# Turning the second token tile with a diagonal on TensorE, and moving gate, mean and split work ahead of four stages

## The chip, the core and the metric

The kernel runs on one core of a Trainium2 chip. A core has a matrix engine (TensorE, PE in the profile, with PEld for its weight loads), a vector engine (VectorE, DVE), a scalar engine (ScalarE, ACT), GpSimd (POOL) and SyncE (SP); the last two mostly issue transfers here. The metric is the device time of one execution in microseconds (us), the median of several runs.

## The reference

Two blocks of two layers each run one after the other on one sequence of 256 tokens of width 1024, in float32. In the first block each of the four sublayers is a "sandwich" that a vector c modulates; in the second it is a plain residual.

```python
def modulation(c, w, b):
    return jnp.split(jax.nn.silu(c) @ w + b, 3, axis=-1)
def sandwich(x, mod, g_pre, g_post, fn):
    shift, scale, gate = mod
    h = rms_norm(x, g_pre) * (1.0 + scale[:, None]) + shift[:, None]
    return x + gate[:, None] * rms_norm(fn(h), g_post)
...
# first block: layer 0 = (pooling + gated linear recurrence mixer, swiglu), layer 1 = (dilated attention, swiglu)
        x = sandwich(x, modulation(c, ada_w[layer, 0], ada_b[layer, 0]), norm_pre[layer, 0], norm_post[layer, 0], mixer)
        x = sandwich(x, modulation(c, ada_w[layer, 1], ada_b[layer, 1]), norm_pre[layer, 1], norm_post[layer, 1], ffn)
...
# second block: layer 0 = retention + window attention, layer 1 = axial attention, each followed by
        h = rms_norm_2(x, norm_mlp[layer])
        x = x + jnp.square(jax.nn.relu(h @ w_mlp_up[layer])) @ w_mlp_down[layer]
```

## The kernel before

The whole program is written out by hand: each engine has its own instruction list, executed in order, and the lists meet only at counting semaphores. No scheduler moves anything. The 256 tokens are two tiles of 128 (`tt` = 0 and 1).

**Products.** Every product with a weight matrix is done in three: SP loads a piece of the weights into a ring of six buffers (`raw`), ACT rounds it to the fp32r format (`whi`), DVE subtracts to get the rest (`wlo`, the function `split`), and PE adds up whi by high, whi by low and wlo by high part of the activations (`hboth`, `hidhi`, `hidlo`). So each DVE split that comes late can stop PE. Small helper products (`mm` on two float32 operands) are issued as two instructions each, so that `x32` in a row is 16 products; `sum_cols`, `sum_gate` and `keep_warm` are of that kind, and all of PE's helpers share one line, 2133.

**Modulation.** silu(c) @ ada_w is added up on DVE: `ada_item` multiplies the slice k (of eight) of a block of 512 columns by silu(c) (`sc`) and adds it to `acc_a` or `acc_b`. POOL's queue brings the slices into `ada_ring`, two halves of four slices. A half is loaded again when its four adds are counted in `ada_step`. PE sums over the partitions by products with `ones`: `sum_cols` for shift and scale, `sum_gate` for the gate. `mod_cols` (DVE) makes the columns `shcol` and `scol` of them; `gate_add` adds the gate's bias, `gate_gain` the gain `norm_post` (buffers `gg`, `grow`). POOL's `bias_row` and `gain_row` load them.

**Turns.** Between two sublayers lies a turn j (0 to 7), the place of this change. y is the sublayer's output in four PSUM banks. ACT's `norms` squares y and the new x and takes the roots; DVE's `renew(j)` gates y (`gate_y`), adds it to x (`update_x`), takes means (`mean_y`, `mean_x`) and scales x by its inverse root into `xn` (`scaled_x`); PE's `turn(j)` transposes xn into PSUM (16 transposes of 128x128), after some products with the identity that `keep_warm` issues; `pre(j)` scales and shifts what was turned and splits it into the next sublayer's `hboth`. Turn 0 takes its xn from ACT.

**Stages in time.** The order is: start and turn 0; `hyb` (with the recurrent stage); turn 1; the feed-forward stage `ffn0`, `swiglu` with modulation sums for later sublayers inside; turn 2; dilated attention; turn 3; `ffn1`, `swiglu_summed`; turn 4; retention and window attention; turn 5; first MLP; turn 6; axial attention; turn 7; second MLP. `tables(LN_EXP)` loads ACT's function table for the roots.

The part of DVE's list around turn 1 and PE's wait inside a turn:

```python
            ada_part(acc_a, 5, 512 * 5, 1)
            mod_gate(0, 2)
            for q in range(4, 6):
                split(2 * FIRST["hyb_out"] + 4 + q)
            renew(1, 0)
            pre(1)
```

## Time and profile before

| | us |
|---|---|
| median of 3 runs (lowest, highest) | 1292.19 (1290.12, 1294.44) |
| the profiled execution, its own time | 1292.33 |
| its span, first to last instruction | 1290.5 |
| PE busy | 1260.3 (98% of the span) |
| DVE busy | 930.7 (72%) |
| ACT busy | 719.0 (56%) |
| POOL busy | 49.6 (4%) |

Busy times are unions of an engine's instructions and lie beside each other. A busy PE need not be a fast one: the profile has beside it the clock that was granted to it, as a share of the full one (mean over the span 0.987). The start of an instruction in the timeline is counted from the start of the span.

### The profile page before, as it was taken

To read this page: it belongs to the slowest core of one execution; us is meant where nothing else is said; L and a number is where in the kernel's file an instruction comes from. 1 tells how busy PE (TensorE), PEld (TensorE's weight loads), DVE (VectorE), ACT (ScalarE), POOL (GpSimd) and SP (SyncE) were. 2 spreads that over 40 slices of the span, in tenths; PEclk is the share of its full clock that TensorE was granted. 3 is DMA by queue.
4 is the path that set the end of the run, shared out by engine and by line. 5 is a ranking of instruction groups with operands and counts; after the bars stand their busy time and mean duration, and the time that the engine had idled before them with its cause. 6 is when DMAs were issued, how large, how long until landed. Compare 5 with 4: busy or idle time off the path is not lost.

```text
span 1290.5 us, 20785 instructions
## 1 busy us (share of the span) xinstructions
PE 1260.3 (98%) x8012; PEld 1141.3 (88%) x8012; DVE 930.7 (72%) x1194; ACT 719.0 (56%) x1070; POOL 49.6 (4%) x76
## 2 busy tenths in 40 slices
PE   8999899999999999999999999999999999999999
PEld 6988799999899878999989899888888888788887
DVE  6779978887799658766676676566666677666665
ACT  3576554444644557444457764665555667655554
POOL 0100000000011000000001000000000000000000
PEclk7899999999899999999999999999999999999999
DMA  9995969996599833655656544455665542456640
GB/s 350 347 328 198 346 228 324 329 334 218 212 347 360 268 85 111 215 197 195 199 191 193 171 149 152 131 176 191 209 206 196 196 147 98 133 191 205 212 166 33
DMA packets 147357, 275.47 MB, mean 213 GB/s; under 512 B 4727, under 2 KB 85391, under 8 KB 147160
## 3 DMA queue, kind: packets, MB, share of 16 engines
q1 hardware_dynamic: 132176, 220.21, 50.6%
q0 software_dynamic: 13872, 52.05, 11.9%
q10 hardware_dynamic: 1240, 2.26, 0.5%
q8 instruction: 47, 0.77, 0.2%
q14 instruction: 22, 0.18, 0.0%
HBM read 273.40 MB, written 1.10 MB: 213 GB/s over the span
## 4 chain that ended last, share of the span: by engine, by line
PE 82%; DVE 9%; DMA 4%; ACT 3%; issue 2%; ACTq 0%; DVEq 0%
PE ps L2133 80%; DVE wlo L1280 3%; DMA ada_ring<-in_ada_w 3%; DVE acc_a L1293 2%; PE ps L2289 1%; ACT whi L532 1%; PE ps L2547 1%; DMA voh<-in_voh 1%; DVE h L1373 0%; DVE hboth L1448 0%; DVE x L1382 0%; ACT h L642 0%; DVE xn L1396 0%; ACT hboth L648 0%; ACT xn L589 0%
## 5 line engine op out<-in xcount | busy, mean ns | idle before, releaser
L1280 DVE TENSOR_TENSOR wlo<-raw,whi 128x1024 fp32r<-128x1024 f32 x400 | 483.3, 1222 | 233.8 <-ACT whi L532 233.3
L532 ACT CAST whi<-raw 128x1024 fp32r<-128x1024 f32 x400 | 416.7, 1049 | 413.3 <-PE ps L2133 401.3
L2133 PE MATMUL ps<-hboth,whi 128*128 128x256 f32 (+1 forms) x2720 | 605.2, 311 | 2.8 <-DVE wlo L1280 1.4
L2133 PE MATMUL ps<-hboth,wlo 128*128 128x256 f32 x1792 | 491.6, 274 | 5.6 <-DVE tmp L1567 4.1
L2133 PEld LDWEIGHTS ps<-hboth,whi 128*128 128x128 f32 x2720 | 447.2, 191 | 32.2 <-issue 6.5
L2133 PEld LDWEIGHTS ps<-hboth,wlo 128*128 128x128 f32 x1792 | 344.0, 192 | 8.5 <-DVE tmp L1567 4.7
L2133 PE MATMUL ps<-whi,hidhi 128*128 128x512 f32 x432 | 164.2, 380 | 0.0
L2133 PE MATMUL ps<-whi,hidlo 128*128 128x512 f32 x432 | 163.8, 379 | 0.0
L2133 PE MATMUL ps<-wlo,hidhi 128*128 128x512 f32 x432 | 163.8, 379 | 0.0
L2133 PE MATMUL ps<-whi,hboth 128*128 128x512 f32 (+1 forms) x512 | 156.1, 376 | 2.6 <-ACT att1o L858 0.8
L2133 PEld LDWEIGHTS ps<-whi,hboth 128*128 128x128 f32 x512 | 95.8, 190 | 18.3 <-issue 5.3
L1293 DVE SCALAR_TENSOR_TENSOR acc_a<-ada_ring,sc,acc_a 128x512 f32<-128x512 f32 (+1 forms) x126 | 94.5, 750 | 9.7 <-DMA ada_ring<-in_ada_w 5.6
L2133 PE MATMUL ps<-wlo,hboth 128*128 128x512 f32 (+1 forms) x256 | 94.0, 367 | 0.0
L2133 PEld LDWEIGHTS ps<-whi,hidlo 128*128 128x128 f32 x432 | 81.7, 189 | 11.5
L2133 PEld LDWEIGHTS ps<-wlo,hidhi 128*128 128x128 f32 x432 | 81.7, 189 | 11.4 <-issue 0.2
L2133 PEld LDWEIGHTS ps<-whi,hidhi 128*128 128x128 f32 x432 | 81.9, 190 | 10.4 <-ACT whi L532 0.2
L2133 PEld LDWEIGHTS ps<-wlo,hboth 128*128 128x128 f32 x256 | 48.8, 191 | 6.6 <-issue 1.4
L458 POOL DMA_DIRECT2D ada_ring<-in_ada_w x40 | 30.1, 754 | 307.2 <-DVE acc_a L1293 221.7
L1567 DVE TENSOR_REDUCE tmp<-ps 128x512 f32<-128x1024 f32 x32 | 39.0, 1217 | 3.5 <-PE ps L2133 3.5
L1572 DVE TENSOR_TENSOR hidlo<-hid,hidhi 128x512 fp32r<-128x512 f32 x32 | 22.1, 692 | 16.6 <-ACT hidhi L742 16.6
L2289 PE MATMUL ps<-ident,xn 128*128 128x128 f32 x128 | 21.3, 323 | 5.6 <-DVE xn L1396 4.9
L2289 PEld LDWEIGHTS ps<-ident,xn 128*128 128x128 f32 x128 | 17.7, 168 | 10.0 <-DVE xn L1396 10.0
(241 smaller groups left out, 1127.9 us busy)
## 6 DMA issues: line engine op xcount, KB each, us to landing
raw<-in_ffn_w_in SPq DMA_DIRECT2D x44, 1024.0 KB, 7.1
ada_ring<-in_ada_w POOLq DMA_DIRECT2D x40, 1024.0 KB, 7.9
raw<-in_w_mlp_up SPq DMA_DIRECT2D x32, 1024.0 KB, 5.3
raw<-in_w_mlp_down SPq DMA_DIRECT2D x32, 1024.0 KB, 4.9
raw<-in_ffn_w_out SPq DMA_DIRECT2D x22, 1024.0 KB, 5.0
raw<-in_att_w_qkv SPq DMA_DIRECT2D x18, 1024.0 KB, 6.2
raw<-in_w_in_even SPq DMA_DIRECT2D x18, 1024.0 KB, 5.1
raw<-in_hyb_w_in SPq DMA_DIRECT2D x10, 1024.0 KB, 11.5
```

The source lines that it names most:

```text
L458: pool.dma_start(ada_ring[:, kh, :, :], src).then_inc(ada_in[kh], 16)
L532: A.copy(whi[:, H % 4, :], raw[:, slot(n), h * HALF:(h + 1) * HALF]).then_inc(s["hi_ready"], 1)
L1280: V.tensor_tensor(wlo[:, H % 4, :], raw[:, slot(n), h * HALF:(h + 1) * HALF], whi[:, H % 4, :].bitcast(F32), ALU.subtract).then_inc(s["lo_ ...
L1293: ins = V.scalar_tensor_tensor(out=out, in0=ada_ring[:, kh, kk, :], scalar=sc[:, k:k + 1], in1=out, op0=ALU.mult, op1=ALU.add)
L1567: V.tensor_reduce(in_order(tmp2[:, g % 3, :], 2), parts_of(UP_BANK[g % 3]), AX, ALU.add) \
L1572: V.tensor_tensor(hidlo2[:, g % 3, :], hid2[:, g % 3, :], hidhi2[:, g % 3, :].bitcast(F32), ALU.subtract).then_inc(s["mhid_lo"], 1)
L2133: return pe.matmul(out, lhsT, rhs, start=first, stop=last, skip_group_check=True)
L2289: m = pe.transpose(turned_ps(j, k)[:, tt * P:(tt + 1) * P], xn[:, tt, k * P:(k + 1) * P], ident[:, :])
L2547: m = pe.transpose(dl_turned(p, i)[:, (j - j0) * P:(j - j0 + 1) * P], dl_block(p, j), ident[:, :])
```

## The change

Six edits, all at the turns and in the work that leads to them.

- **Diagonal.** At all turns the second tile is no longer scaled by DVE (ACT at turn 0) and then transposed. A 128x128 diagonal matrix (`diag`, the identity times the inverse roots) is made instead, and PE multiplies the unscaled x by it, which transposes and scales at once: eight float32 products instead of eight transposes. The PSUM banks of the turns change with it.
- **Wide column sums.** `sum_cols` multiplies by all 128 columns of `ones` instead of one.
- **Adds on PE.** Of the last block of modulation ahead of turn 1, the slices k = 6 and 7 are no longer added by DVE: PE multiplies them from the ring straight into the column sums, behind the last four of these.
- **Bias in the accumulator.** For gates 0 and 1 the bias row (one partition, the rest zero) is the addend of the first add, so that one pass, `whole_gate`, takes the place of `gate_add` and `gate_gain`; gate 1's pass moves ahead of the last two splits of ffn0, and its sums ahead of the last group of down products. Both bias rows are now loaded first on POOL's queue, 4 KB each, instead of 128 equal rows each.
- **Means, squares, splits.** `mean_y` comes ahead of the gating, ACT's order of squares at turn 3 changes, one split at turn 1 moves behind `renew`, ACT's table load moves earlier in both swiglu variants.
- **Warming products.** Seven at turn 1 become one (which signals the column sums), seven at turn 3 become four, nineteen at turn 4 fourteen.

```diff
-        TURN_BANKS.update({1: TURN_BANKS[0], 3: TURN_BANKS[0], 6: TURN_BANKS[4], 7: TURN_BANKS[5]})
+        TURN_BANKS.update({1: (2, 3, 4, 5, 4, 5, 6, 7), 2: (4, 1, 0, 1, 0, 7, 6, 7), 6: TURN_BANKS[4], 7: TURN_BANKS[5]})
+        TURN_BANKS[3] = TURN_BANKS[1]
...
+        DVE_LAST, PE_LAST = (4, 5), (6, 7)
...
             def bias_row(j):
+                if j < 2:
+                    pool.wait_ge(s["gg_zero"], 1)
+                    pool.dma_start(gg[0:1, j, :], row_of(t["ada_b"][j // 2, j % 2, 2 * D:], D)[0:1, :]) \
+                        .then_inc(s[f"wrow_in{j}"], 16)
+                    return
...
+            pool.memset(gg[:, :, :], 0.0).then_inc(s["gg_zero"], 1)
+            bias_row(0)
+            bias_row(1)
...
             ada_blocks(0, [(0, n) for n in GATE])
-            bias_row(0)
-            bias_row(1)
             gain_row(0)
...
             def norms(j):
...
                     square_y(j - 1, 1)
                     root_y(j - 1, 0)
                     square_y(j - 1, 2)
-                    square_x(j, 0)
+                    if j != 3:
+                        square_x(j, 0)
                     square_y(j - 1, 3)
                     root_y(j - 1, 1)
+                    if j == 3:
+                        square_x(j, 0)
                 else:
                     square_x(j, 0)
...
                     A.activation(tmp1[:, g % 2, :], ps[:, 2 * (g % 2), :], ACT.Silu).then_inc(s["gate_ready"], 1)
+                    if isinstance(it, int) and g == NG1 - 1:
+                        tables(LN_EXP)
...
-                    if isinstance(it, int) and g == NG1 - 1:
-                        tables(LN_EXP)
...
                     gate(g + 1, it)
+                    if isinstance(it, int) and g == NG1 - 2:
+                        tables(LN_EXP)
...
-                tables(LN_EXP)
...
-            for tt, lo, hi in ((0, 0, D), (1, 0, 256), (1, 256, D)):
-                act.wait_ge(s["root_x"], tt + 1)
-                act.wait_ge(s["ssq_x"], 2 * tt + 2)
-                A.activation(xn1[:, tt, lo:hi], x[:, tt, lo:hi], ACT.Copy,
-                             scale=small[:, 5, 3 + tt:4 + tt]).then_inc(s["xn_ready"], 1)
+            act.wait_ge(s["root_x"], 1)
+            act.wait_ge(s["ssq_x"], 2)
+            A.activation(xn1[:, 0, :], x[:, 0, :], ACT.Copy, scale=small[:, 5, 3:4]).then_inc(s["xn_ready"], 1)
+            act.wait_ge(s["const_in"], 48)
+            act.wait_ge(s["root_x"], 2)
+            A.activation(diag[:, :], ident[:, :], ACT.Copy, scale=small[:, 5, 4:5]).then_inc(s["diag_ready"], 1)
...
             def ada_item(acc, b, n, k, it=0, bias=None):
...
-                if k == 0:
+                if k == 0 and bias is not None:
+                    dve.wait_ge(s[f"wrow_in{bias}"], 16)
+                    ins = V.scalar_tensor_tensor(out=out, in0=ada_ring[:, kh, kk, :], scalar=sc[:, k:k + 1],
+                                                 in1=gg[:, bias, n:n + 512], op0=ALU.mult, op1=ALU.add)
+                elif k == 0:
...
-                dve.wait_ge(s["gate_added"], j + 1)
+                dve.wait_ge(s["gate_added"], j - 1)
...
+            def whole_gate(j, bank):
+
+                dve.wait_ge(s["gates_sum"], j + 1)
+                dve.wait_ge(s["grow_in"], 16 * (j + 1))
+                V.tensor_tensor(gg[:, j, :], flat(bank), grow[:, :], ALU.mult).then_inc(s["gates_ready"], 1)
...
-            def scaled_x(j, tt, lo, hi):
-
-                dve.wait_ge(s["root_x"], 2 * j + tt + 1)
-                V.tensor_scalar(xn_of(j)[0][:, tt, lo:hi], x[:, tt, lo:hi], r_x[:, tt:tt + 1], None, ALU.mult) \
+            def scaled_x(j):
+
+                dve.wait_ge(s["root_x"], 2 * j + 1)
+                V.tensor_scalar(xn_of(j)[0][:, 0, :], x[:, 0, :], r_x[:, 0:1], None, ALU.mult) \
                     .then_inc(s["xn_ready"], 1)
+
+            def scaled_diag(j):
+
+                dve.wait_ge(s["root_x"], 2 * j + 2)
+                V.tensor_scalar(diag[:, :], ident[:, :], r_x[:, 1:2], None, ALU.mult).then_inc(s["diag_ready"], 1)
             def renew(j, bank=None):
                 p = j - 1
                 if j in (1, 2, 3, 4):
                     dve.wait_ge(s["gates_ready"], p + 1)
+                    mean_y(p, 0)
                     gate_y(p, 0)
                     gate_y(p, 1)
-                    mean_y(p, 0)
                     update_x(p, 0)
+                    mean_y(p, 1)
                     gate_y(p, 2)
-                    mean_y(p, 1)
                     gate_y(p, 3)
                     mean_x(j, 0)
                     update_x(p, 1)
                     mean_x(j, 0)
                     add_y(p, 2)
                     add_y(p, 3)
-                scaled_x(j, 0, 0, D)
+                scaled_x(j)
                 mean_x(j, 1)
+                scaled_diag(j)
                 if bank is not None:
                     mod_cols(j, bank)
-                scaled_x(j, 1, 0, 256)
-                scaled_x(j, 1, 256, D)
...
-                body(NG1 - 1, 0, (), range(-2, 0))
+                body(NG1 - 1, 0, (), ())
+                if modulations:
+                    whole_gate(1, 2)
+                split_some(NG1 - 1, 0, range(-2, 0))
...
-            ada_block(acc_a, 0, 0)
+            ada_block(acc_a, 0, 0, 0)
             proj("hyb_in", HYB[1:2], 1)
-            ada_block(acc_a, 1, 512)
+            ada_block(acc_a, 1, 512, 0)
...
-                    body(0, ada=(acc_b, 6, 0))
-                    body(1, ada=(acc_b, 7, 512))
+                    body(0, ada=(acc_b, 6, 0), bias=1)
+                    body(1, ada=(acc_b, 7, 512), bias=1)
...
             split(2 * FIRST["hyb_out"] + 6)
             split(2 * FIRST["hyb_out"] + 7)
-            ada_part(acc_a, 5, 512 * 5, 1)
-            mod_gate(0, 2)
-            for q in range(4, 6):
-                split(2 * FIRST["hyb_out"] + 4 + q)
+            for k in DVE_LAST:
+                ada_item(acc_a, 5, 512 * 5, k)
+            whole_gate(0, 2)
+            split(2 * FIRST["hyb_out"] + 8)
             renew(1, 0)
+            split(2 * FIRST["hyb_out"] + 9)
             pre(1)
             swiglu(FIRST["ffn0"], 0, True)
-            mod_gate(1, 2)
             renew(2, 3)
             pre(2)
             mod_gate(2, 2)
...
             def sum_cols(acc, n, bank):
                 for i in range(16):
-                    m = mm(ps[:, bank, i:i + 1], acc[:, n + i * P:n + (i + 1) * P], ones[:, 0:1])
+                    m = mm(ps[:, bank, i:i + P], acc[:, n + i * P:n + (i + 1) * P], ones[:, :])
                 m.then_inc(s["cols_sum"], 1)
...
             def turn(j, warm=0):
                 xn, _ = xn_of(j)
-                keep_warm(warm, {1: 1, 2: 0, 3: 1, 4: 0}.get(j, 3))
-                for tt in range(2):
-                    for k in range(KD):
-                        if k == 0 or tt == 1 and k == 2:
-                            pe.wait_ge(s["xn_ready"], 3 * j + 1 + tt + k // 2)
-                        m = pe.transpose(turned_ps(j, k)[:, tt * P:(tt + 1) * P],
-                                         xn[:, tt, k * P:(k + 1) * P], ident[:, :])
-                        if tt == 1:
-                            m.then_inc(s["turned"], 1)
+                keep_warm(warm, {1: 1, 2: 5, 3: 1, 4: 0}.get(j, 3))
+                pe.wait_ge(s["xn_ready"], j + 1)
+                for k in range(KD):
+                    pe.transpose(turned_ps(j, k)[:, 0:P], xn[:, 0, k * P:(k + 1) * P], ident[:, :])
+                pe.wait_ge(s["diag_ready"], j + 1)
+                for k in range(KD):
+                    mm(turned_ps(j, k)[:, P:S], x[:, 1, k * P:(k + 1) * P], diag[:, :]).then_inc(s["turned"], 1)
...
             def swiglu(n, call, j):
...
                     pe.wait_ge(s["hhid_lo"], G + g + 1 + 2 * it)
+                    if isinstance(it, int) and g == NG1 - 2:
+                        pe.wait_ge(s["ada_step"], 8 * 8)
+                        sum_gates(acc_b, 0, 2)
                     down(H0 + 8 + 6 * g, it, hid_c(hidhi1, g % 2), hid_c(hidlo1, g % 2), first)
...
-            pe.wait_ge(s["ada_step"], 8 * 6)
-            sum_cols(acc_a, 2 * 512, 0)
-            turn(1, 7)
+            pe.wait_ge(s["ada_step"], 8 * 6 - len(PE_LAST))
+            pe.wait_ge(ada_in[1], 16 * 6)
+            for i in range(16):
+                m = mm(ps[:, 0, i:i + P], acc_a[:, 1024 + i * P:1024 + (i + 1) * P], ones[:, :])
+                for k in PE_LAST if i >= 12 else ():
+                    m = mm(ps[:, 0, i:i + P], ada_ring[:, 1, k - 4, (i - 12) * P:(i - 11) * P],
+                           sc[:, k:k + 1].to_broadcast([P, P]), False, True)
+            m.then_inc(s["ada_step"], len(PE_LAST))
+            mm(ps[:, 1, 0:P], ident[:, :], ident[:, :]).then_inc(s["cols_sum"], 1)
+            turn(1)
             swiglu(FIRST["ffn0"], 0, 1)
             pe.wait_ge(s["gates_ready"], 2)
             sum_cols(acc_a, 0, 3)
             sum_gate(acc_a, 4 * 512, 2, 0)
-            turn(2)
+            turn(2, 0)
             pe.wait_ge(s["mod_ready"], 3)
...
-            turn(3, 7)
+            turn(3, 4)
             swiglu_summed(FIRST["ffn1"], 3)
-            turn(4, 19)
+            turn(4, 14)
```

The next two pieces are DVE's list at turn 1, from the last adds of modulation to the end of `renew`, before and then now. `acc_a` is the accumulator, `ps` a PSUM bank, `gg` the gate, `h` the gated output, `small` the means and roots, `wlo` a split of weights.

```order
L1293 SCALAR_TENSOR_TENSOR acc_a<-ada_ring,sc,acc_a 128x512 x4
L1337 TENSOR_TENSOR gg<-ps,gg 128x1024
L1343 TENSOR_TENSOR gg<-gg,grow 128x1024
L1280 TENSOR_TENSOR wlo<-raw,whi 128x1024 x2
L1373 TENSOR_TENSOR h<-ps,gg 128x512 x2
L1359 TENSOR_SCALAR small<-stat 128x1
L1382 SCALAR_TENSOR_TENSOR x<-h,small,x 128x512 x2
L1373 TENSOR_TENSOR h<-ps,gg 128x512
...
L1382 SCALAR_TENSOR_TENSOR x<-h,small,x 128x512 x2
L1396 TENSOR_SCALAR xn<-x,small 128x1024
...
L1396 TENSOR_SCALAR xn<-x,small 128x256
L1396 TENSOR_SCALAR xn<-x,small 128x768
```

```order
L1311 SCALAR_TENSOR_TENSOR acc_a<-ada_ring,sc,acc_a 128x512 x2
L1372 TENSOR_TENSOR gg<-ps,grow 128x1024
L1294 TENSOR_TENSOR wlo<-raw,whi 128x1024
L1383 TENSOR_SCALAR small<-stat 128x1
L1397 TENSOR_TENSOR h<-ps,gg 128x512 x2
L1406 SCALAR_TENSOR_TENSOR x<-h,small,x 128x512 x2
L1383 TENSOR_SCALAR small<-stat 128x1
...
L1420 TENSOR_SCALAR xn<-x,small 128x1024
...
L1426 TENSOR_SCALAR diag<-ident,small 128x128
...
L1294 TENSOR_TENSOR wlo<-raw,whi 128x1024
```

Two of the four adds, one of the two passes over the gate and one of the two splits are gone from ahead of the first h; `mean_y` (line 1383) stands ahead of it; and where xn of the second tile was written in two pieces the diagonal is written, with a split behind.

PE at turn 1, from the last product of the stage before to the first of the next (`hboth` by `whi`), before and then now (the four groups of sums and ring products before the end alternate):

```order
L2133 MATMUL ps<-whi,hboth 128x512
L2133 MATMUL ps<-ones,acc_a 128x1 x16
L2133 MATMUL ps<-ident 128x128 x7
L2289 MATMUL ps<-ident,xn 128x128 x16
L2133 MATMUL ps<-hboth,whi 128x256 x2
```

```order
L2164 MATMUL ps<-whi,hboth 128x512
L2164 MATMUL ps<-ones,acc_a 128x128 x13
L2164 MATMUL ps<-sc,ada_ring 128x128 x2
L2164 MATMUL ps<-ones,acc_a 128x128
L2164 MATMUL ps<-sc,ada_ring 128x128 x2
...
L2164 MATMUL ps<-sc,ada_ring 128x128 x2
L2164 MATMUL ps<-ident 128x128
L2318 MATMUL ps<-ident,xn 128x128 x8
L2164 MATMUL ps<-diag,x 128x128 x8
L2164 MATMUL ps<-hboth,whi 128x256 x2
```

The sums are 128 columns wide, eight products on the ring are new, six of the seven products with the identity are gone, and eight of the transposes are now products with `diag`.

## Rows read from the trace of the kernel before

**Rows 1.** The page: the chain of work that ended last, share by engine.

```profile
PE 82%; DVE 9%; DMA 4%; ACT 3%; issue 2%; ACTq 0%; DVEq 0%
```

**Rows 2.** Stretches: window, length, busy PE PEld DVE ACT POOL, PEclk, DMA share, GB/s.

```profile
200.00:240.00 40.00, 40.00 (x303) 38.35 (x302) 35.27 (x41) 18.25 (x20) 3.75 (x5) 1.00 0.98 328
```

**Rows 3.** Timeline of DVE, turn 1: start, length, operation, idle before and releaser.

```profile
140.96 3.11 DVE L1293 SCALAR_TENSOR_TENSOR acc_a<-ada_ring,sc,acc_a 128x512 f32<-128x512 f32 x4
143.99 1.22 DVE L1337 TENSOR_TENSOR gg<-ps,gg 128x1024 f32<-128x1024 f32 x1
...
146.38 2.35 DVE L1280 TENSOR_TENSOR wlo<-raw,whi 128x1024 fp32r<-128x1024 f32 x2
...
150.65 1.42 DVE L1382 SCALAR_TENSOR_TENSOR x<-h,small,x 128x512 f32<-128x512 f32 x2 [0.66 <-ACT small L598]
...
154.89 0.75 DVE L1396 TENSOR_SCALAR xn<-x,small 128x1024 f32<-128x1024 f32 x1
...
156.42 0.89 DVE L1396 TENSOR_SCALAR xn<-x,small 128x256 f32<-128x256 f32 x2 [0.38 <-ACT small L598]
```

**Rows 4.** Timeline of PE, turn 1.

```profile
146.44 3.63 PE L2133 MATMUL ps<-ones,acc_a 128*128 128x1 f32 x32
...
155.69 3.46 PE L2289 MATMUL ps<-ident,xn 128*128 128x128 f32 x16 [3.95 <-DVE xn L1396]
160.02 0.46 PE L2133 MATMUL ps<-hboth,whi 128*128 128x256 f32 x2 [0.87 <-DVE hboth L1443]
```

**Rows 5.** Stretches at turns 1 and 2, columns as in rows 2.

```profile
152.00:155.00 3.00, 0.00 (x0) 0.00 (x0) 2.92 (x8) 2.82 (x12) 0.00 (x0) 1.00 1.04 381
...
156.00:158.00 2.00, 2.00 (x11) 2.00 (x10) 0.92 (x3) 0.28 (x2) 0.00 (x0) 0.50 1.10 349
...
337.00:339.00 2.00, 2.00 (x20) 1.97 (x19) 1.34 (x4) 1.24 (x5) 0.39 (x1) 1.00 1.06 415
...
340.00:343.00 3.00, 3.00 (x9) 1.77 (x9) 2.92 (x8) 2.81 (x12) 0.34 (x1) 0.50 0.33 131
```

**Rows 6.** Timeline of PE, turn 2.

```profile
337.04 4.40 PE L2133 MATMUL ps<-ones,acc_a 128*128 128x1 f32 x32
...
343.14 3.56 PE L2289 MATMUL ps<-ident,xn 128*128 128x128 f32 x16
346.54 1.02 PE L2133 MATMUL ps<-acc_a,ones 128*128 128x512 f32 x2
347.42 0.46 PE L2133 MATMUL ps<-hboth,whi 128*128 128x256 f32 x2
```

**Rows 7.** Timeline of PE's weight loads, turn 4.

```profile
671.71 4.43 PEld L2133 LDWEIGHTS ps<-ident 128*128 128x128 f32 x38
677.09 0.86 PEld L2289 LDWEIGHTS ps<-ident,xn 128*128 128x128 f32 x8 [0.95 <-DVE xn L1396]
```

**Rows 8.** Timeline of DVE, turn 2.

```profile
338.05 1.41 DVE L1382 SCALAR_TENSOR_TENSOR x<-h,small,x 128x512 f32<-128x512 f32 x2 [0.66 <-ACT small L598]
...
342.29 0.75 DVE L1396 TENSOR_SCALAR xn<-x,small 128x1024 f32<-128x1024 f32 x1
```

**Rows 9.** Timeline of PE, first products of the stages behind turns 3 and 4.

```profile
498.87 0.35 PE L2133 MATMUL ps<-hboth,wlo 128*128 128x256 f32 x1 [1.18 <-DVE hboth L1443]
...
679.66 0.46 PE L2133 MATMUL ps<-hboth,whi 128*128 128x256 f32 x2
```

**Rows 10.** Timeline of DVE and PE, start and recurrent stage.

```profile
37.84 0.17 DVE L1326 TENSOR_TENSOR shcol<-ps,cols 128x8 f32<-128x8 f32 x1 [5.71 <-PE ps L2133]
...
80.12 0.48 DVE L1290 TENSOR_SCALAR acc_a<-ada_ring,sc 128x512 f32<-128x512 f32 x1 [2.23 <-DMA ada_ring<-in_ada_w]
...
91.88 2.05 PE L2133 MATMUL ps<-pooled,sq 128*128 128x128 f32 x16 [0.82 <-DVE att L1647]
```

**Rows 11.** Timeline of POOL and DVE: a ring half's load, and its later adds.

```profile
144.36 0.75 POOL L458 DMA_DIRECT2D ada_ring<-in_ada_w  x1 [4.54 <-DVE acc_a L1293]
...
184.55 3.11 DVE L1293 SCALAR_TENSOR_TENSOR acc_b<-ada_ring,sc,acc_b 128x512 f32<-128x512 f32 x4
```

More of the change, by code:

```diff
@@ L116, in program @@
         small = sb(ctx, "small", [P, 6, 16])
+        diag = sb(ctx, "diag", [P, P])
         with ExitStack() as first:
@@ L1281, in split, with ada_item @@
                                 whi[:, H % 4, :].bitcast(F32), ALU.subtract).then_inc(s["lo_ready"], 1)
-            def ada_item(acc, b, n, k, it=0):
+            def ada_item(acc, b, n, k, it=0, bias=None):
                 kh, kk = k // 4, k % 4
@@ L1317, in ada_first, with ada_block @@
                 dve.wait_ge(s["ada_used"], a + 1)
-            def ada_block(acc, b, n):
+            def ada_block(acc, b, n, bias=None):
                 for kh in range(2):
-                    ada_part(acc, b, n, kh)
+                    ada_part(acc, b, n, kh, 0, bias)
             def mod_cols(j, bank):
@@ L1463, in swiglu, with body @@
                 H0, G = 2 * n, NG1 * call
-                def body(g, it=0, before=range(2), after=range(2, 6), ada=None):
+                def body(g, it=0, before=range(2), after=range(2, 6), ada=None, bias=None):
                     dve.wait_ge(s["gate_ready"], G + g + 1 + 2 * it)
@@ L1474, in body @@
                     if ada:
-                        ada_part(*ada, 0, it)
+                        ada_part(*ada, 0, it, bias)
                     split_some(g, it, after[:2])
```

17 lines of the change are left out of this document (8 added, 9 removed).

## Prediction

> **What bounds the kernel now.** I read the chain that ended last first: TensorE (PE) holds 82% of it, VectorE (DVE) 9% [rows 1]. Then the table of stretches: inside the first feed-forward stage PE is busy for 40.00 of 40.00 us at the full clock while the DMA engines are 98% busy [rows 2]. So inside the big stages PE alone sets the time, and what is left lies where PE has nothing to multiply: at the turns, between the last product of a stage and the first of the next. There the order of the timeline rows of DVE and PE must be read side by side. At the first turn DVE works without a break from 140.96 until it waits 0.66 us for a root ahead of 150.65: four last adds into the accumulator, two passes over the gate of 1.22 us each (the first is shown), two splits of weights, then the gated output. The scaled first tile ends at 155.64, the second at 157.31 [rows 3]. PE is out of work and waits 3.95 us for it, then turns the tile and starts its next product at 160.02 [rows 4]. Two things hurt: the DVE chain, and the clock. The granted clock is 1.00 while PE stands idle at 152 to 155, and then 0.50 (1.2 instead of 2.4 GHz) while it does the transposes [rows 5]. At the second turn PE never idles, yet its clock is 0.50 from 340 to 343, after sixteen pairs of one-column products [rows 5, 6]. Nothing in a later stage can give the lost time back, since PE is never waiting there, and no stage can swallow a gain as long as DMA keeps up: PE's row in the feed-forward stage has no gap.
>
> **Part by part.** Prices first. A float32 product of 128x128 by 128 columns is two instructions; at the fourth turn 38 instructions, 19 products, take 4.43 us, 0.233 us a product, and eight transposes take 0.86 us, 0.108 each [rows 7]. At the second turn at half clock sixteen transposes take 3.56 us, 0.22 each [rows 6]. The product with the diagonal is not in the trace; the nearest row is the product with the identity, of the same shape and type, so 0.233. Its bounds are 0.108 (the transpose) and twice 0.233 (half clock).
>
> *First turn.* DVE: two adds instead of four (3.11 us for four, so 1.55 off), one gate pass instead of two (1.22 off), one split moved behind (1.18 off) [rows 3]. What began at 148.65 (146.38 and 2.35, less an overlap of 0.1) begins at about 144.8. The mean now stands ahead of the gated products, so the root is ready when they end, and the idle 0.66 us before the row at 150.65 goes as well: x of the first tile from 146.2 to 147.6. The second tile is bound by others: the last product ends at 146.6, ScalarE (ACT), in order, takes the square of the new x first (ready at 147.0, 0.8 us), then the square of the last y bank (to 148.6); DVE gates it (0.7), updates x (1.4), scales the first tile (0.75) and is done at 151.6 instead of 155.64. The roots of the second tile follow at about 152.5, and in place of two scalings (0.89 us) DVE writes the diagonal, an eighth as wide as the full tile whose row takes 0.75 us: 0.15.
> PE: from 146.44 sixteen column sums, now 128 columns wide, and eight products that take over the two adds: 24 x 0.233 = 5.6, one more for the semaphore, to 152.3. That is 0.5 us later than the old idle began, and 0.7 after the scaled tile, so now PE is late and not DVE. Eight transposes at full clock (0.86) to 153.1, eight diagonal products (1.86) to 155.0. Column k=0 has a bank of its own and is ready at 153.4; the shift-and-scale columns (DVE, 0.5 us, behind the column sums at 152.3) and the moved split end at 154.4, then 0.55 and 0.4 us for the first h. First product at 155.5 instead of 160.02: **4.5 us**. Bounds: 3.2 (PE at half clock for the diagonal products and half of the rest of the turn) and 4.9.
>
> *Second turn.* Gate pass and table load move into the stage's end, where DVE waits anyway; the second gate pass (1.22) goes. DVE then waits for the squares of y, not for itself: x starts at about 336.0 instead of 338.05, the scaled tile ends at 341.3 instead of 343.04 [rows 8]. PE: sixteen wide sums from 337.04, 3.7 us, to 340.75; a gate sum at full clock, 1.0 (its twin takes 1.02), to 341.8; transposes to 342.7; the diagonal is there at 342.6; 1.86, to 344.5; the second gate sum to 345.5. Before: 347.42 [rows 6]. The sums of the gate moved ahead of the last down products are the same work in another place: nothing. So **2.0 us**, though the float32 products are twice as dear as transposes: the clock pays for them. Behind it, the loads of the modulation weights wait for the finished x and come 1.8 earlier, so the attention stage, where DVE and these loads set the pace, moves along.
>
> *Third turn.* The wide sums keep the clock, four warming products instead of seven; the mean is early (0.6 us off), ACT's order changes so that the second tile does not lose it; the diagonal replaces 0.9 us. Transposes at 494.3, diagonal products from 495.6, first h at 497.5 and first product at 497.6 instead of 498.87 [rows 9]: **1.2**.
>
> *Fourth turn.* The table load is hidden now, DVE is about 1 us early, the roots 0.7; but the eight dearer products end at 679.1 and the first product follows, instead of 679.66 [rows 9]: **0.5**. At the last three turns k=0 is ready 0.1 us sooner and PE is 0.3 later, which DVE covers: **0.3** together.
>
> *The start.* PE has a backlog: DVE waits 5.71 us for PE's column sums before it goes on at 37.84, so the dearer turn (8 x 0.125 = 1.0) goes straight in. Some of it is done at 0.50 clock, about 1.4 us in all. Later, in the recurrent stage, DVE waits 2.23 us for the modulation weights and PE in turn 0.82 for DVE's merge [rows 10], with shorter waits of the same kind near it. The two bias rows, 1 MB on the queue ahead of those weights, shrink to 8 KB; at the 330 GB/s of the stretch in [rows 2], which I use for lack of a nearer one, 1 MB is 3.2 us. So DVE is early by about what PE lost, and PE's waits there vanish: loss 1.4, return 1.4, **0**. Bounds: 1.4 lost and 1.7 won. The bias in the accumulator makes four first adds a little dearer, inside stretches where DVE waits.
>
> Sum: 4.5 + 2.0 + 1.2 + 0.5 + 0.3 + 0 = 8.5. The profiled execution has 1292.33 us (span 1290.5 and 1.8 around it), 0.14 over the median of the runs. 1292.33 - 8.5 = **1283.8 us**.
>
> **A rule against it.** The granted clock fell at the second turn while PE was busy for all of 340 to 343 and the 3 us before [rows 5, 6]. The Trainium skill (TensorE: Matmul & The Clock Gate, Part 1: The HAM clock gate) says that the lower rate is the state after idleness and that a busy engine releases it. By that, the one-column products would have held the clock, and making them wide would change nothing in it; the row says that they did not hold it. What the rule leaves open, whether wide float32 products hold it, is a rival below.
>
> **The rivals.**
> *The wide products do not hold the clock.* For it: it fell in a stretch that was all PE work. Against: 38 products of this kind at the fourth turn ran at 0.117 us an instruction, the full rate [rows 7]. Then the second turn goes at 0.22 a transpose and 0.46 a product from 340: first product at about 350, 2.6 later than before; the first turn gives 1.0, the third nothing. 1.0 - 2.6 + 0.8 = -0.8: 1293.1 us.
> *The start is not repaid.* PE's delay runs through the recurrent stage, because its waits there are shorter than they look: 1285.2. *The start is free:* the clock comes back sooner with more wide products in it, and the earlier weights are worth 1.7: 1282.1.
> *ACT sets the pace at turns one and two.* Its square of x now stands before the square of the last y and waits for DVE; if this eats half of both, 1287.1.
> *Slower: a held ring half.* PE now reads the last half of the weight ring and frees it only at about 152, so the next load, issued at 144.36 before, goes out 8 us later. DVE reads it in the adds at 184.55, which come at about 180 [rows 11]. From there each us of lateness stops DVE, whose next splits PE waits for. It decides when the load takes over 28 us; to end 0.3% slower it must take over 40: 1292.3 + 3.9 = 1296.2. Against it: later loads go out by the same rule, and PE's row in that stage has no gap [rows 2]. It also contains the case that the change does not do what it says there, since the two adds then cost what they saved.
>
> **How the numbers follow.** Likeliest, as summed: 0.52. Start free 0.17, start not repaid 0.14, ACT 0.08, clock 0.06, ring 0.03. About 0.3% (3.9 us) is what a measurement of this kernel can tell from no change. Faster by more: the first four, 0.91, taken as 0.90; the clock rival is no difference, 0.07; slower 0.03. The range reaches from 1280.5 (start free and the first turn at its bound with more of the second) to 1288.0 (ACT's case with the third turn missing); the clock and ring cases lie outside.
>
> **What would show it.** Right: PE's wait at the first turn gone, the granted clock 1.00 through turns one to three, a diagonal product near 0.233 us, first products 4.5, 2.0 and 1.2 us nearer to the last product of the stage before. Wrong: a clock of 0.50 at a turn; PE waiting for the diagonal for more than half a us; a column product in the start at half clock with the recurrent stage ending over 1 us later than before; DVE waiting for the ring after 160.

## The result, and the profile after

The changed kernel takes **1280.34 us** (median of 4 runs, 1278.90 to 1282.52) beside 1291.19 for the kernel before, measured together with it: ratio 0.9914, 95% interval 0.9897 to 0.9931. Two further measurements of the same kernel gave 1277.84 us (0.9896, 0.9877 to 0.9916) and 1279.92 us (0.9911, 0.9893 to 0.9929). So it is faster, as forecast, but by 10.9, 14.1 and 11.0 us between the medians and not by 8.5; the three medians lie 0.16, 2.7 and 0.6 below the range's lower end.

The profiled execution of the changed kernel has a span of 1280.7 us. Its chain reads almost as [rows 1] did:

```profile
PE 82%; DVE 8%; DMA 5%; ACT 3%; issue 2%; ACTq 0%; POOL 0%; DVEq 0%; POOLq 0%
```

Turn 1 in PE's timeline, against [rows 4], from the last product before it to the first behind it:

```profile
142.87 0.38 PE L2164 MATMUL ps<-whi,hboth 128*128 128x512 f32 x1
143.08 3.06 PE L2164 MATMUL ps<-ones,acc_a 128*128 128x128 f32 x26
...
147.99 0.61 PE L2164 MATMUL ps<-sc,ada_ring 128*128 128x128 f32 x4
148.44 0.39 PE L2164 MATMUL ps<-ident 128*128 128x128 f32 x2
148.66 1.04 PE L2318 MATMUL ps<-ident,xn 128*128 128x128 f32 x8
149.54 1.95 PE L2164 MATMUL ps<-diag,x 128*128 128x128 f32 x16
151.64 0.46 PE L2164 MATMUL ps<-hboth,whi 128*128 128x256 f32 x2 [0.16 <-DVE hboth L1471]
```

The 3.95 us of waiting is gone. From the first column sum to the first product of the next stage it is 151.64 - 143.08 = 8.56 us, where it was 160.02 - 146.44 = 13.58. DVE at the same place, against [rows 3]:

```profile
139.05 1.22 DVE L1372 TENSOR_TENSOR gg<-ps,grow 128x1024 f32<-128x1024 f32 x1
...
142.76 1.41 DVE L1406 SCALAR_TENSOR_TENSOR x<-h,small,x 128x512 f32<-128x512 f32 x2
...
147.00 0.75 DVE L1420 TENSOR_SCALAR xn<-x,small 128x1024 f32<-128x1024 f32 x1
...
148.47 0.29 DVE L1426 TENSOR_SCALAR diag<-ident,small 128x128 f32<-128x128 f32 x1 [0.66 <-ACT small L607]
```

The scaled tile is ready at 147.75 and PE takes it up at 148.66: PE is now the late one, by 0.9, as forecast (0.7). The diagonal is ready at 148.76, 0.8 before PE wants it. Turn 2 comes next, against [rows 6], and then a stretch of each of the two turns (columns as in [rows 2]), against [rows 5]:

```profile
328.80 3.73 PE L2164 MATMUL ps<-ones,acc_a 128*128 128x128 f32 x32
332.37 1.02 PE L2164 MATMUL ps<-acc_a,ones 128*128 128x512 f32 x2
333.23 1.04 PE L2318 MATMUL ps<-ident,xn 128*128 128x128 f32 x8
334.10 1.95 PE L2164 MATMUL ps<-diag,x 128*128 128x128 f32 x16
335.89 1.02 PE L2164 MATMUL ps<-acc_a,ones 128*128 128x512 f32 x2
336.35 0.79 PE L2164 MATMUL ps<-hboth,whi 128*128 128x256 f32 x2
```

```profile
146.00:149.00 3.00, 3.00 (x30) 3.00 (x29) 2.23 (x7) 2.27 (x9) 0.10 (x1) 1.00 1.04 343
...
331.00:334.00 3.00, 3.00 (x24) 2.47 (x23) 2.34 (x7) 2.44 (x10) 1.28 (x2) 1.00 0.06 20
```

The granted clock is 1.00 where it was 0.50. The row of the eight products with the diagonal is 1.95 us long, but its end overlaps what follows. By the starts, 334.10 and 335.89, a product takes 0.22 us, and a transpose, 333.23 to 334.10, 0.11.

Three traces of each kernel (those above, before_again, before_third, after_again, after_third) give the length of every stretch. A turn runs from the end of the last product of a stage to the start of the first of the next; times in us, the gain from the means.

| stretch | before | changed | gain | forecast |
|---|---|---|---|---|
| start to first product | 41.0, 39.8, 37.1 | 38.7, 38.6, 38.3 | 0.8 | -1.4 |
| first stage (hyb) | 105.4, 103.3, 105.9 | 104.4, 102.5, 102.8 | 1.7 | 1.4 |
| turn 1 | 13.6 in all | 8.6 in all | 5.0 | 4.5 |
| ffn0 | 177.0, 179.0, 177.0 | 177.1 to 177.2 | 0.5 | 0 |
| turn 2 | 10.4, 10.4, 10.6 | 7.5 in all | 2.9 | 2.0 |
| attention | 141.3, 140.5, 139.4 | 142.5, 140.2, 140.1 | -0.5 | 0 |
| turn 3 | 10.1, 11.5, 11.5 | 8.8 in all | 2.3 | 1.2 |
| turn 4 | 7.7 in all | 7.0 in all | 0.8 | 0.5 |
| turns 5 to 7 together | 12.6 in all | 13.3 in all | -0.7 | 0.3 |
| all other stages | | | -1.5 | 0 |

The sum is 11.3, and so is the difference of the mean spans (1289.0 and 1277.8). Turns 1 to 4 give 11.0 of it. Most of the last row is the two MLP stages: in each, PE waits about 2 us for DVE once (1.9 in the changed kernel, 2.1 before), and behind three of the changed kernel's six such waits, in two traces, the clock was 0.50 for a while (some 1.6 us each time), behind none of the six of before. Nothing in these stages is changed. In all the traces of this document the stage came out that much longer in 2 of 14 cases with the kernel before and its variants and in 7 of 22 with the changed kernel and its variants, so chance is enough to explain it.

### The profile page after: what moved, and what is told of

Same layout as the page of the kernel before. It is cut to its first block, busy times and chain, and to the rows that moved or that the text cites. A ratio compares the mean times of both kernels' runs of the same rounds, so it can differ in the third digit from the quotient of the medians.

```text
span 1280.7 us, 20863 instructions
## 1 busy us (share of the span) xinstructions
PE 1257.1 (98%) x8064; PEld 1139.8 (89%) x8064; DVE 924.3 (72%) x1183; ACT 718.5 (56%) x1069; POOL 51.4 (4%) x77
## 4 chain that ended last, share of the span: by engine, by line
PE 82%; DVE 8%; DMA 5%; ACT 3%; issue 2%; ACTq 0%; POOL 0%; DVEq 0%; POOLq 0%
PE ps L2164 81%; DMA ada_ring<-in_ada_w 4%; DVE wlo L1294 2%; DVE acc_a L1311 2%; ACT whi L541 1%; PE ps L2585 1%; PE ps L2318 1%; DMA voh<-in_voh 1%; ACT h L654 0%; DVE hboth L1476 0%; DVE x L1406 0%; ACT hboth L656 0%; ACT hboth L649 0%; PE ps L2693 0%; DVE xn L1420 0%
## 5 line engine op out<-in xcount | busy, mean ns | idle before, releaser
L2164 PEld LDWEIGHTS ps<-wlo,hidhi 128*128 128x128 f32 x432 | 81.7, 189 | 11.5 <-issue 0.2
L598 ACT ACTIVATE xn<-x 128x512 f32<-128x512 f32 x32 | 19.9, 623 | 11.5 <-DVE x L1413 7.1
L754 ACT ACTIVATE hid<-tmp 128x512 f32<-128x512 f32 x32 | 20.2, 631 | 2.4
## 6 DMA issues: line engine op xcount, KB each, us to landing
raw<-in_hyb_w_in SPq DMA_DIRECT2D x10, 1024.0 KB, 12.6
```

What stands on the lines that cost most here:

```text
L598: A.activation(xn_of(j)[0][:, i // 2, c], x[:, i // 2, c], ACT.Square, accum_out=stat[:, 4 + i:5 + i]).then_inc(s["ssq_x"], 1)
L754: A.activation(hid2[:, g % 3, :], tmp2[:, g % 3, :], ACT.Square).then_inc(s["mhid"], 1)
L2164: return pe.matmul(out, lhsT, rhs, start=first, stop=last, skip_group_check=True)
```

## The experiments

The theory was the prediction's own: the clock at the turns and DVE's chain at turn 1. The rival was that the surplus comes from elsewhere, above all from the start, where the first trace of the changed kernel had its first product 2.3 us earlier. Each ratio is to the kernel before, measured beside it.

### Both kernels again

No edit.

> The kernel before, unchanged, for a second trace. Theory (the change holds the clock in the start): the same start, first product of the first stage at 41.0 us within 0.3, the granted clock 0.50 somewhere between 36 and 44, again at 340 to 343. Rival (the start of the first trace was chance: a late table load and an unlucky clock): the first product comes anywhere from 38.5 to 41.5 and the drop at 36 to 44 can be missing.

> The changed kernel, unchanged, for a second trace and closer times. Theory: 1280 us within 1.5, first product of the first stage at 38.7 within 0.3, clock 1.00 from 22 us through turn 4. Rival (chance): the start moves by over 0.5 us, and the drop of the clock behind the wait in the first MLP stage (856 us) comes or stays away, which is worth about 1.6 us.

> The changed kernel unchanged, for a third trace beside the next three. Theory: 1279 us within 1.5, turns 1 to 7 of the same length within 0.1 as in its two traces (8.6, 7.5, 8.8, 7.0, 4.4, 4.4, 4.4), start and attention stage free to move by 1 to 2.

Measured: before_again 1291.54 us, first product at 39.8; after_again 1277.84 and after_third 1279.92 (above), first products at 38.6 and 38.3, turns 1 to 7 equal within 0.1. So the turns of the changed kernel repeat. The rest wanders: by up to 2.4 us a stretch in the changed kernel, by up to 3.9 in the kernel before, whose turn 3 is also once 10.1 and twice 11.5. The clock was not 1.00 all the way from 22 us as expected: in both new traces of the changed kernel it was at 0.50 for some 3 us behind 36 us.

### The width of the column sums, taken out and put in alone

```diff
 # narrow_sums (changed kernel), turns 2 and 3; before_wide_sums (kernel before): the reverse
-                    m = mm(ps[:, bank, i:i + P], acc[:, n + i * P:n + (i + 1) * P], ones[:, :])
+                    m = mm(ps[:, bank, i:i + 1], acc[:, n + i * P:n + (i + 1) * P], ones[:, 0:1])
```

> The changed kernel with the column sums of turns 2 and 3 one column wide as before (turn 1 keeps its wide ones). Theory (wide sums hold the clock): 0.50 again from about 332 at turn 2, where the gate sum, transposes and products with the diagonal take twice their time, about 1.0 + 1.0 + 1.9 = 3.9 us more at most, 2.5 to 4 slower in all with turn 3, 1283 to 1284.5. Rival (the clock stays up since PE has no gap, the gain is DVE's): no change, 1280.3.

> The kernel before with one edit alone: its column sums are 128 columns wide. Theory (the clock): at turn 2 it stays at 1.00, PE then waits for the scaled second tile, first product of the attention stage 8.5 to 9.2 us after the last product of the stage before instead of 10.4; turn 1 little, since its idle wait stays; turn 3 up to 1 less. 1.5 to 2.5 us faster than before. Rival (the width does nothing): same as before within 0.5 at every turn.

Measured: narrow_sums 1283.50 us (0.9929, 0.9908 to 0.9949), 5.7 more than the changed kernel measured beside it (after_again); turn 2 takes 10.86 and turn 3 10.50, 5.0 more together. Its PE timeline and a stretch at turn 2:

```profile
329.63 4.55 PE L2164 MATMUL ps<-ones,acc_a 128*128 128x1 f32 x32
...
335.89 1.92 PE L2318 MATMUL ps<-ident,xn 128*128 128x128 f32 x8
337.60 2.60 PE L2164 MATMUL ps<-diag,x 128*128 128x128 f32 x16
```

```profile
335.00:338.00 3.00, 3.00 (x12) 2.34 (x11) 0.10 (x1) 0.00 (x0) 0.77 (x1) 0.50 0.77 203
```

PE is busy for 3.00 of 3.00 us and the clock is 0.50. With one-column sums and all other edits, turn 2 is 0.4 longer than in the kernel before: in this trace the earlier DVE chain and the diagonal gain nothing there while the clock is low.

before_wide_sums: 1289.45 beside 1290.82 (0.9992, 0.9978 to 1.0006), no difference that its interval shows, where 1.5 to 2.5 us were expected. Turn 2 takes 9.8, not 10.4 and not the expected 8.5 to 9.2, with the clock at 1.00, and here is where the rest went:

```profile
342.59 2.55 PE L2289 MATMUL ps<-ident,xn 128*128 128x128 f32 x16 [1.47 <-DVE xn L1396]
...
346.32 0.46 PE L2133 MATMUL ps<-hboth,whi 128*128 128x256 f32 x2 [0.32 <-DVE hboth L1443]
```

PE, no longer slowed, waits for DVE. In these traces the wide sums alone give 0.6 at turn 2 and the other edits alone -0.4, all together 2.9. This idle time of 1.47 us did not lower the clock. Turns 1 and 3 take 12.6 and 9.8 in this one trace, 1.0 and 1.2 below the means of before; the time does not show them.

The traces of this document together settle whether the width decides. In all seven with one-column sums at turns 2 and 3 the clock was at 0.50 for a part of both turns. In all eleven with wide sums there it was 1.00 throughout both. What varies is the moment of the drop. In before (from 339.7) and narrow_sums (from 332) it fell while PE was still at the sums. In before_small_bias_b, a run of the last group below, it came only behind them, and turn 2 took 9.1:

```profile
331.11 3.63 PE L2150 MATMUL ps<-ones,acc_a 128*128 128x1 f32 x32
334.60 1.10 PE L2150 MATMUL ps<-acc_a,ones 128*128 128x512 f32 x2
335.92 3.62 PE L2306 MATMUL ps<-ident,xn 128*128 128x128 f32 x16 [0.21 <-DVE xn L1413]
```

The sums run at full speed here and the sixteen transposes at the lower clock.

### DVE's part at the turns

```diff
 # adds_on_dve (changed kernel); with no products on the ring, their signal goes too
-        DVE_LAST, PE_LAST = (4, 5), (6, 7)
+        DVE_LAST, PE_LAST = (4, 5, 6, 7), ()
 # means_late (changed kernel): renew as before in this
-                    mean_y(p, 0)
                     gate_y(p, 0)
                     gate_y(p, 1)
+                    mean_y(p, 0)
                     update_x(p, 0)
-                    mean_y(p, 1)
                     gate_y(p, 2)
+                    mean_y(p, 1)
```

> The changed kernel with all four last adds of turn 1 on DVE again and no products on the ring. Theory (DVE's chain is back as the bound): PE idles 2 to 3 us for the scaled tile and turn 1 takes 10.1 us, 1.5 longer, or 11 to 12 if the clock falls in the idle time. Rival (PE was the bound with its 24 products): 1 to 1.8 us shorter, 7 us.

> The changed kernel with the means of y behind the gating again, as before; all else kept. Theory (PE paces turns 1 and 2, DVE turns 3 and 4): turns 1 and 2 longer by 0 to 0.4, turns 3 and 4 by 0.6 each, in all 1.2 to 2 slower. Rival (DVE's chain paces all four): 0.6 at each, 2.4 slower.

Measured: adds_on_dve 1282.30 us (0.9926, 0.9912 to 0.9941). Turn 1 takes 10.45, 1.9 more, and its row shows both costs of the theory, the wait and the clock (2 us for eight transposes that took 1.04 at the full clock):

```profile
148.01 1.97 PE L2318 MATMUL ps<-ident,xn 128*128 128x128 f32 x8 [2.35 <-DVE xn L1420]
```

means_late 1282.93 us (0.9944, 0.9930 to 0.9958), 3.0 more than after_third, measured beside it. Turns 1 to 4 are longer by 0.2, 0.6, 1.1 and 0.6. The rival fits better: only at turn 1 has PE enough of a lead to hide the wait for the root; at turn 2 the slack was 0.3 (in the changed kernel's trace the scaled tile ends at 332.92, PE takes it up at 333.23), and I had taken PE's sums for the bound.

### The diagonal itself

```diff
 # transposed_1to4: TRANSPOSED = [1, 2, 3, 4]; turn0_transposed: [0]; diag_1to3: [0, 4, 5, 6, 7]
-                for k in range(KD):
-                    mm(turned_ps(j, k)[:, P:S], x[:, 1, k * P:(k + 1) * P], diag[:, :]).then_inc(s["turned"], 1)
+                if j in TRANSPOSED:      # DVE (ACT at turn 0) scales the tile in two pieces, as before
+                    for k in range(KD):
+                        pe.transpose(turned_ps(j, k)[:, P:S], xn[:, 1, k * P:(k + 1) * P], ident[:, :])
...
```

> The changed kernel with the second tile of turns 1 to 4 scaled by DVE and transposed as before, all other edits kept. Theory (the diagonal itself is worth nothing: PE pays 1.0 us for what DVE saves, 0.6): each of the four turns within 0.5 of the changed kernel, in all 0.4 to 1.5 us faster. Rival (the diagonal carries the gain, since it takes 0.6 us of DVE work and holds the clock): each turn 0.5 to 1 longer, in all 2 to 4 slower, with the clock at 0.50 in one of them.

> The changed kernel with turn 0 alone as before: the second tile is scaled and transposed. Theory (the float32 products with the diagonal keep the clock up in the start): the clock falls to 0.50 between 36 and 44 again, the first product comes at 39.5 or later, 1 to 2 us slower than the changed kernel, 1281.5. Rival (the clock there has nothing to do with them): PE saves the 1.0 us by which eight such products are dearer than transposes, first product at 37.7, 1279.3.

> The changed kernel with the diagonal at turns 1 to 3 alone; turns 0 and 4 to 7 scale the second tile and transpose it. Theory (there the diagonal costs PE more than it saves): turns 5 to 7 take 4.2 instead of 4.4, turn 4 6.7, the start 1.0 less at an equal clock, in all 1.5 to 2 us faster than the changed kernel in the same call. Rival (the start varies by its clock whatever turn 0 does): 0.9 faster from turns 4 to 7, no more.

Measured: transposed_1to4 1280.58 us (0.9914, 0.9899 to 0.9929). Turns 1 to 4 take 8.8, 7.7, 9.5 and 6.7: longer by 0.25, 0.2 and 0.7, shorter by 0.2. So by these rows the diagonal is worth 0.9 us there, less than the rival said and not the loss that I expected; the time doesn't tell the two apart. turn0_transposed 1279.21 (0.9906, 0.9887 to 0.9924), first product at 37.7 with no lower clock behind the sums: the full clock in the start does not need the diagonal. In the rows of turn 0 the eight products with the diagonal cost 0.9 more than transposes. The total does not show that: the changed kernel beside it had 1277.84, and the first stage took 104.5 where it took 102.5. diag_1to3 1278.96 (0.9913, 0.9897 to 0.9929) beside 1279.92 for the changed kernel: the rows show turns 5 to 7 at 4.2 each and turn 4 at 6.75, 0.9 in all, and the first product at 36.6; the time doesn't tell these two apart either. It is the version to keep by the rows, not by a measured total.

### The start and the first stage

```diff
 # before_new_start (kernel before): turn 0 with the diagonal, small bias rows first, one pass for gates 0 and 1
 # before_small_bias (kernel before): the same without the diagonal
+            pool.memset(gg[:, :, :], 0.0).then_inc(s["gg_zero"], 1)
+            bias_row(0)
+            bias_row(1)
...
-            ada_block(acc_a, 0, 0)
+            ada_block(acc_a, 0, 0, 0)
 # old_start (changed kernel): turn 0 transposes, and the zeroing and rows move here
             ada_blocks(0, [(0, GATE[0])])
+            pool.memset(gg[:, :, :], 0.0).then_inc(s["gg_zero"], 1)
+            bias_row(0)
+            bias_row(1)
...
 # bias_rows_loaded (changed kernel): old rows loaded into idle buffers, the gain row behind them
+            pool.dma_start(grow[:, :], row_of(t["ada_b"][0, 0, 2 * D:], D)).then_inc(s["spare_in"], 16)
+            pool.dma_start(spare[:, :], row_of(t["ada_b"][0, 1, 2 * D:], 512)).then_inc(s["spare_in"], 16)
+            ada_blocks(2, [(1, n) for n in SHIFT_SCALE])
+            pool.wait_ge(s["spare_in"], 32)
             gain_row(0)
-            ada_blocks(2, [(1, n) for n in SHIFT_SCALE])
```

> The kernel before with the start of the changed one: diagonal at turn 0, small bias rows first on the queue, bias in the accumulator and one pass for gates 0 and 1 at their old places. Theory (the earlier first product of the changed kernel was chance): first product at 40 to 41.5, stage up to turn 1 103 to 106 as before, turns 1 and 2 shorter by up to 1.2 each from the gate pass, 1 to 2.4 us faster than before. Rival (the new start itself is worth 2 us): first product at 38.7, in all 3.5 to 4.5 faster.

> The changed kernel with all of its start put back: turn 0 scales and transposes, and the zeroing and bias rows stand behind the first block of modulation weights on POOL's queue. Theory (the first product at 38.6 instead of 40.2 is the clock's chance, no edit's doing): first product at 37 to 38.5, which is 1.0 ahead of the changed kernel's usual one, time within 1.5 of it, 1278 to 1280. Rival (the edits of the start bring it together): first product at 39.7 to 41 with the clock at 0.50 for 6.8 us behind 33 us, and 1.5 to 2.5 slower, 1281 to 1282.

> The kernel before, a third trace. Theory (chance): the first product can come before 39, and the lower clock behind 33 us for less than 6.8. Rival (the old start always has it): 39.6 to 41 and 6.8 us again.

> The changed kernel with 0.75 MB of the old bias rows loaded again at their old place of POOL's queue, into buffers that nothing reads (the computation is complete). Theory (the rows held up the modulation weights): the stage from the first product to turn 1 takes 0.8 to 1.5 us longer than in the changed kernel (104.4 and 102.5 in its two traces), 1279 to 1280. Rival (nothing waits for them): no difference beyond the 2 us by which the stage varies anyway.

> The kernel before with the bias edit alone: the two bias rows are 4 KB each instead of 128 equal rows, first on POOL's queue, and are added in the first add, so that gates 0 and 1 need one pass instead of two; everything else as before. Theory (the 1 MB of bias rows held up the modulation weights of the recurrent stage): DVE's waits for these weights ahead of 85 us, 3.8 to 5.9 us in most traces of before, shrink to under 2, the stage up to turn 1 takes 102 to 103.5 instead of 105.3, turn 1 is 1.2 shorter from the gate pass, 2.5 to 4 us faster than before. Rival (the bytes are hidden): the stage takes 105 as before, and 0.8 to 1.4 faster in all from turn 1.

> The same kernel again, for a second trace: what the stage up to turn 1 varies by itself. Theory: 102 to 103.5 again, DVE's waits for the weights under 2 us. Rival: 105 in at least one of the two.

Measured, the start: before_new_start 1287.48 us (0.9983, 0.9968 to 0.9998), first product at 41.1, first stage 102.0 where 103 to 106 were expected, turn 1 12.3. old_start 1278.14 (0.9906, 0.9892 to 0.9919), first product at 39.1, between theory and rival, after a stretch at the lower clock. before_third 1288.65, first product at 37.1 at the full clock. One stretch of the last two each:

```profile
34.00:40.00 6.00, 6.00 (x28) 5.91 (x28) 3.67 (x9) 2.87 (x6) 2.12 (x3) 0.50 1.04 389
```

```profile
33.00:37.00 4.00, 3.28 (x29) 3.09 (x28) 2.43 (x7) 2.38 (x4) 1.22 (x2) 1.00 1.06 390
```

The same old start comes with either clock, and so does the new one (narrow_sums had its first product at 41.5). Over all traces the first product comes at 36.6 to 41.0 where turn 0 transposes (nine traces, mean 38.5) and at 38.3 to 41.5 where it has the diagonal (nine, mean 39.1). So the start varies by chance far more than by the 0.9 for the diagonal. In the first trace of before, PE was also 1.4 us late from the beginning: its first wait, for a table on ACT's queue (voh), ended at 11.15, in no other trace after 10.2.

Measured, the first stage: before_small_bias 1287.73 beside 1289.62 (0.9980, 0.9969 to 0.9991), the second trace 1285.37. The stage takes 103.6 and 104.9 (the latter with 3.4 us at the lower clock in its middle), turn 1 11.7 and 11.5. DVE's waits for the weights in before_third and then in before_small_bias, the first products at 37.1 and 37.8:

```profile
62.94 0.49 DVE L1290 TENSOR_SCALAR acc_a<-ada_ring,sc 128x512 f32<-128x512 f32 x1 [1.68 <-DMA ada_ring<-in_ada_w]
66.48 3.12 DVE L1293 SCALAR_TENSOR_TENSOR acc_a<-ada_ring,sc,acc_a 128x512 f32<-128x512 f32 x4 [0.70 <-DMA ada_ring<-in_ada_w]
...
76.69 0.49 DVE L1290 TENSOR_SCALAR acc_a<-ada_ring,sc 128x512 f32<-128x512 f32 x1 [3.49 <-DMA ada_ring<-in_ada_w]
```

```profile
62.97 0.75 DVE L1298 SCALAR_TENSOR_TENSOR acc_a<-ada_ring,sc,gg 128x512 f32<-128x512 f32 x1 [0.90 <-DMA ada_ring<-in_ada_w]
66.43 3.12 DVE L1304 SCALAR_TENSOR_TENSOR acc_a<-ada_ring,sc,acc_a 128x512 f32<-128x512 f32 x4 [0.35 <-DMA ada_ring<-in_ada_w]
...
75.11 0.49 DVE L1301 TENSOR_SCALAR acc_a<-ada_ring,sc 128x512 f32<-128x512 f32 x1 [0.74 <-DMA ada_ring<-in_ada_w]
```

5.87 us of waiting became 1.99 in this pair, and the stage 105.9 became 103.6. But the waits do not follow the bias rows alone: before_again, with the old rows, waits for these weights 0.40 us (stage 103.3), and the first trace of the changed kernel, with the small ones, 4.05 (stage 104.4). Two of its three waits:

```profile
64.25 0.75 DVE L1305 SCALAR_TENSOR_TENSOR acc_a<-ada_ring,sc,gg 128x512 f32<-128x512 f32 x1 [1.61 <-DMA ada_ring<-in_ada_w]
...
76.63 0.49 DVE L1308 TENSOR_SCALAR acc_a<-ada_ring,sc 128x512 f32<-128x512 f32 x1 [1.84 <-DMA ada_ring<-in_ada_w]
```

Over all traces the stage takes 103.3 to 107.3 with the old rows (four traces, mean 105.5) and 102.0 to 104.9 with the small ones (fourteen, mean 103.2). So it is shorter with the small rows, by 2.3 between these means (1.7 in the table); that the bytes had held the weights up is the likely reason and not shown. The time of before_small_bias does not size it either, since turn 1 alone, 1.9 to 2.1 shorter there, covers the 1.9 us between the medians. bias_rows_loaded (1278.70; 0.9901, 0.9886 to 0.9916; stage 102.75) cannot decide it: with the gain row moved behind the first weights it put only 0.25 MB more ahead of them.

## Why the prediction was right and wrong, step by step

The direction and the two mechanisms at the turns were right. Three terms were sized too small: the start and its return, put at 0 (measured 2.4), and turns 2 and 3, where the clock decides (2.0 and 1.2 against 2.9 and 2.3). The last three turns, sized with the wrong sign, and the clock in the MLP stages took part of that back. I name the steps in the order of the forecast.

- **First turn, 4.5: 5.0.** That PE would be late and not DVE, by 0.7, came out at 0.9; adds_on_dve shows DVE as the bound it replaced. The float32 products of the sums went at 0.223 instead of 0.233 (13 from 143.08 to 145.98), and the diagonal's write took 0.29, not 0.15, hidden.
- **Second turn, 2.0: 2.9.** With the wide sums the clock stayed at 1.00 in every trace, so "the wide products do not hold the clock" is out. That the clock fell "after" the one-column products was misread for the trace of before: it fell at 339.7, during them. The forecast's own times give 1.9, not 2.0. The size was off mostly since I laid the last gate sum before the first product in full (1.0), where the next product began 0.46 us after it; the sums and the other gate sum were each 0.1 shorter as well.
- **Third turn, 1.2: 2.3.** I sized it from one trace with little of the lower clock there, and against that trace it was near (10.12 to 8.77); in two other traces of before this turn took 11.5. Most of it is the clock's again: narrow_sums gives 1.7 of it back, means_late, with the clock at 1.00, 1.1.
- **Fourth turn, 0.5: 0.8.** The clock has no part in it, it is 1.00 there in every trace. means_late gives 0.6 of it back, so the earlier means carry most. **The last three turns, +0.3: -0.7.** "PE is 0.3 later, which DVE covers" failed: DVE covers nothing there. From the first transpose to the next stage's first product it was 2.57 us and is 2.81 (1.01 of transposes and 1.80 behind them), and each turn grew by 0.24.
- **The start and its return, 0: 2.4 in the means, 3.4 in the first pair of traces.** This is the step that failed most, and in part by bad luck. The cost of 1.0 was near (0.9 in the rows of turn 0; not the 1.4 that went into the sum), and the return of the bias rows' bytes was bounded at 1.7 over the start's loss. What I had not counted was that the start itself comes at either clock, and that the trace of before was a late one. Of the 2.4, 0.8 is the start, which varies by more than that by chance, and 1.7 the first stage, which is shorter with the small rows; by which wait stays open.
- **Not in the sum:** the clock was at 0.50 for the first products of ffn0 in before_again, which made that stage 2 us longer than in the other two traces; no trace of the changed kernel has it.
- **The held ring half** cost nothing: its next load went out at 148.90, 5.8 us behind the stage's last product, where that of [rows 11] went 2.1 ahead of it, and DVE's adds at 176.58 did not wait. **ACT as the pace** did not show at turns 1 and 2.
- **The range** was built from bounds for single terms. Turns 2 and 3 are both short of the low clock once the sums are wide, so their terms grow together, and the start varies besides. The kernel before wanders in its clock (mean granted clock 0.980 to 0.991 over its runs, 0.991 to 0.996 in the changed kernel), and one trace of it shows one draw. Without the 1.4 that the MLP stages took back by chance in the means, the time would lie further below the range.
- **Not tested alone:** the moved split, the earlier table load, the order of the squares at turn 3 and the fewer warming products; their shares of turns 1, 3 and 4 are not known.
- **Small readings.** The "38 products" at full rate in the first rival are 38 instructions, 19 products.

PE was busy at turn 2 of narrow_sums from the sums on, and the clock was 0.50 for all of 335 to 338; in before_wide_sums it idled 1.47 us and the clock stayed at 1.00. So at turns 2 and 3 the width of the sums decided it, 14 turns against 22 in the traces here. The rule that I weighed (the Trainium skill, TensorE: Matmul & The Clock Gate, Part 1: The HAM clock gate: idleness brings the lower rate) does not cover that.

## What to carry to other kernels

Price the clock before the instructions: making one-column sums wide cost 0.1 us here and was worth 5 at two turns, and at turn 2 of narrow_sums everything else that was changed gained nothing while the clock was low. Where two limits stand close together, an edit on either alone can show almost nothing, so the two must be tried together before one is dropped. A stretch whose clock is a matter of chance needs several traces before a term is sized from it, and so does a wait: one pair of traces made the bias rows look worth 3.9 us of waiting, and other traces with either kind of rows did not bear it out.

## What the runs showed of the hardware

- The granted clock fell to 0.50 during or soon behind sixteen one-column float32 products at turns 2 and 3 in all seven traces that have them (in narrow_sums from 332 us, PE busy throughout), and in none of the eleven with the same sums 128 columns wide. These cost hardly more at the full clock (3.73 us for 32 instructions, 3.63 in [rows 4]).
- The clock behind the same wait of about 2 us in the MLP stages fell in some executions (9 of 36) and not in others, and cost some 1.6 us each time. In the start it fell in some executions too.
- A float32 product with the diagonal and a transpose, both 128x128 by 128: 0.22 and 0.11 us at the full clock by the starts at turn 2 (1.79 and 0.87 us for eight).
